# A decoder step on one core: twelve output-projection tiles multiplied as six pairs with seven block products, sample tokens kept transposed, loops unrolled, attention buffers in one shared block

## The diff under test

- Output tiles 2 to 13 are taken in six pairs. A pair's weights and the activations are each seen as 2 x 2 blocks (two feature tiles by two halves of the input features; two halves of the input features by two halves of the tokens). Seven products of sums of blocks (`PRODUCTS`) stand for the eight plain block products.
- The sums of activations (T1 to T4) are formed once, by VectorE, and split into hi and lo by ScalarE and VectorE. The sums of weights (S1 to S4) are formed by VectorE for each pair, and each of the seven left operands is split as weights were before. The products are put together by ScalarE (one copy) and VectorE (seven additions) for each pair.
- The residual is loaded later, by columns; the final norm's weights are loaded earlier, into the memory keys' place.
- The sample tokens are handled in transposed form from start to end: their residual add is done by GpSimd, with no transpose for each tile.
- Two tiles instead of three are done in two passes, with the token half that holds the sample tokens first.
- The two loops of the plan are unrolled. The attention buffers share one block of memory with the T operands.

```diff
-TWICE = 3
-Y_BLOCKS = ((0, 1, 2, 3, 4), (0, 1), (2, 3, 4))
+TWICE = 2
+FIRST_PAIRED, LAST_PAIRED = 2, KT - TWICE - 1
+Y_BLOCKS = ((0, 1, 2, 3), (2, 3), (0, 1))
+Y_COLS = ((0, TOK), (2 * P, TOK), (0, 2 * P))
...
+PRODUCTS = (("A11", "B11"), ("A12", "B21"), ("S2", "T2"), ("S1", "T1"), ("S3", "T3"), ("S4", "B22"), ("A22", "T4"))
+HALF_KT = KT // 2
...
+    while n < N_TILES:
+        kind, e, c = TILES[n]
+        paired = kind == "y" and c == 0 and FIRST_PAIRED <= e <= LAST_PAIRED
+        out.append((n, n + 1) if paired else (n,))
...
+SUMS_AT = (("S1", 0, -1), ("S2", 0, 0), ("S1", 1, 0), ("S2", 1, 1), ("S3", 0, 3), ("S3", 1, 4), ("S4", 0, 5), ("S4", 1, 6))
+SUM_SLOT = {"S1": 0, "S3": 0, "S2": 2, "S4": 2}
...
+def Y_NAT_AT(n):
+    e = TILES[n][1]
+    if e < FIRST_PAIRED:
+        return IN_END + (11, 16)[e]
+    if UNIT_OF[n] not in PAIR_AT or e > LAST_PAIRED - 2:
+        return DONE[n] + 1
+    return DONE[n] + (7 if e % 2 else 4)
+
+T_ADDS = ((2, -7), (4, -6), (5, -5), (3, -4), (6, 1), (0, 1), (1, 2), (7, 2))
+T_SPLITS = tuple((t, half) for t in (2, 1, 3, 4) for half in range(2))
+
...
-PER_TURN = 8
-LOOPS = {4 * FIRST_IN + 8: 3, IN_END + 8: (KT - TWICE - 2) // 2}
...
+        arena = sb("arena", [P, 8 * HALF_KT * HALF])
...
+        t_hi = {t: operand(f"t{t}_hi", 2 * t - 2, F32R) for t in range(1, 5)}
+        t_lo = {t: operand(f"t{t}_lo", 2 * t - 1, F32R) for t in range(1, 5)}
+        t_raw = {t: operand(f"t{t}_raw", place, F32) for t, place in ((1, 4), (3, 5), (2, 6), (4, 7))}
...
+        w_sum = sb("w_sum", [P, 4, 4 * P])
...
-                if IN_END - 2 <= s <= IN_END + 1:
-
-                    i = s - (IN_END - 2)
-                    sp.wait_ge(s_clo, 4 * i + 4)
-                    sp.dma_start(nat[:, i, :], x_t[i]).then_inc(s_res[i], 16)
-                if s == IN_END + 2:
-                    sp.dma_start(y_s_nat, xs).then_inc(s_res[4], 16)
-                    sp.wait_ge(s_unit, len(order))
+                if s == IN_END + 3:
+                    sp.wait_ge(s_tadd, len(T_ADDS))
+                    sp.wait_ge(s_clo, KT)
+                    for i in range(4):
+                        cols = slice(512 * i, 512 * (i + 1))
+                        sp.dma_start(nat[:, :, cols], x_t.rearrange("t p f -> p t f")[:, :, cols]).then_inc(s_res[i], 16)
...
+            def product(q):
+                u, o = OPS[q]
+                k = PAIR_AT[u]
+                p, i = divmod(o, 2)
+                out = product_out(k, p)
+                pe.wait_ge(s_lo, q + 1)
+                if i == 0:
+                    wait_bank(u, p)
+                b = PRODUCTS[p][1]
+                if b[0] == "T":
+                    t = int(b[1])
+                    if k == 0:
+                        pe.wait_ge(s_tlo, T_SPLITS.index((t, i)) + 1)
+                    right_hi, right_lo = (x[:, 4 * i:4 * i + 4, :] for x in (t_hi[t], t_lo[t]))
+                else:
+                    first = (HALF_KT if b[1] == "2" else 0) + 4 * i
+                    cols = slice(HALF, TOK) if b[2] == "2" else slice(0, HALF)
+                    right_hi, right_lo = (x[:, first:first + 4, cols] for x in (act_hi, act_lo))
+                hi, lo = w_hi[:, q % SPLIT_RING, :], w_lo[:, q % SPLIT_RING, :]
+                for j in range(4):
+                    w = slice(j * P, (j + 1) * P)
+                    for m, (lhs, rhs) in enumerate(((hi, right_hi), (hi, right_lo), (lo, right_hi))):
+                        last = nc.tensor.matmul(out, lhs[:, w], rhs[:, j, :], start=(i == 0 and j == 0 and m == 0),
+                                                stop=(i == 1 and j == 3 and m == 2))
+                last.then_inc(s_quarter, 1)
+            def turn_ready(use):
                 if use["tb"] >= 1:
...
+            def part_copy(k):
+                act.wait_ge(s_quarter, START[PAIRS_OF_TILES[k]] + 2)
+                if k == 0:
+                    act.wait_ge(s_kout, 16 * len(NAT_K))
+                else:
+                    act.wait_ge(s_pdve, 7 * (k - 1) + 2)
+                nc.scalar.activation(part[:, 0, :], product_out(k, 0), ACT.Copy).then_inc(s_pact, 1)
+
...
+            def operand_hi(j):
+                t, half = T_SPLITS[j]
+                if j == 0:
...
+                nc.scalar.activation(t_hi[t][:, kts, :], t_raw[t][:, kts, :], ACT.Copy).then_inc(s_thi, 1)
...
+            def weight_sum(k, j):
+                name, i, _ = SUMS_AT[j]
+                before = len(SUMS_AT) * k
+                raw = {w: LOAD_OF_RAW[k, w, i] for w in ("A11", "A12", "A21", "A22")}
+                s1, s2 = w_sum[:, SUM_SLOT["S1"] + i, :], w_sum[:, SUM_SLOT["S2"] + i, :]
+                if name == "S3":
+                    dve.wait_ge(s_sum, before + SUM_TURN["S2", i] + 1)
+                    dve.wait_ge(s_lo, SPLIT_AT[k, "S1", i] + 1)
+                if name == "S4":
+                    dve.wait_ge(s_lo, SPLIT_AT[k, "S2", i] + 1)
+                if k and name in ("S1", "S2"):
+                    dve.wait_ge(s_lo, SPLIT_AT[k - 1, "S3" if name == "S1" else "S4", i] + 1)
+                if name == "S1":
+                    last = nc.vector.tensor_tensor(s1, wait_raw(dve, raw["A21"]), wait_raw(dve, raw["A22"]), ALU.add)
+                if name == "S2":
+                    dve.wait_ge(s_sum, before + SUM_TURN["S1", i] + 1)
+                    last = nc.vector.tensor_tensor(s2, s1, wait_raw(dve, raw["A11"]), ALU.subtract)
+                if name == "S3":
+                    last = nc.vector.tensor_tensor(s1, wait_raw(dve, raw["A11"]), wait_raw(dve, raw["A21"]), ALU.subtract)
+                if name == "S4":
+                    dve.wait_ge(s_sum, before + SUM_TURN["S2", i] + 1)
+                    last = nc.vector.tensor_tensor(s2, wait_raw(dve, raw["A12"]), s2, ALU.subtract)
+                last.then_inc(s_sum, 1)
+            def part_out(k, p):
+                u = PAIRS_OF_TILES[k]
+                first, second = UNITS_OF_TILES[u]
+                c1, U, X = (part[:, i, :] for i in range(3))
+                out = product_out(k, p)
+                dve.wait_ge(s_quarter, START[u] + 2 * p + 2)
+                if p == 1:
+                    dve.wait_ge(s_pact, k + 1)
+                    wait_tall(dve, first)
+                    nc.vector.tensor_tensor(tall[:, 0, 0:HALF], out, c1, ALU.add).then_inc(s_pdve, 1)
+                if p == 2:
+                    nc.vector.tensor_tensor(U, out, c1, ALU.add).then_inc(s_pdve, 1)
+                if p == 3:
+                    dve.wait_ge(s_pdve, 7 * k + 2)
+                    nc.vector.tensor_tensor(X, out, U, ALU.add).then_inc(s_pdve, 1)
+                if p == 4:
+                    nc.vector.tensor_tensor(U, out, U, ALU.add).then_inc(s_pdve, 1)
+                    dve.wait_ge(s_pdve, 7 * k + 4)
+                    wait_tall(dve, second)
+                    nc.vector.tensor_tensor(tall[:, 1, HALF:TOK], product_out(k, 3), U, ALU.add).then_inc(s_pdve, 1)
+                if p == 5:
+                    nc.vector.tensor_tensor(tall[:, 0, HALF:TOK], out, X, ALU.add).then_inc(s_pdve, 1)
+                if p == 6:
+                    nc.vector.tensor_tensor(tall[:, 1, 0:HALF], out, U, ALU.add).then_inc(s_pdve, 1)
+            def operand_add(j):
+                kt = T_ADDS[j][0]
+                if j == 0:
+                    dve.wait_ge(s_fin, 3)
+                if kt < H:
+                    dve.wait_ge(s_ofree, USE["C", LAST_STEP["dil", kt]]["ob"] + 1)
+                if kt < 2:
+                    dve.wait_ge(s_ofull, USE["C", LAST_STEP["dil", 3]]["ob"] + 1)
+                b11, b12 = cat_t[:, kt, 0:HALF], cat_t[:, kt, HALF:TOK]
+                b21, b22 = cat_t[:, HALF_KT + kt, 0:HALF], cat_t[:, HALF_KT + kt, HALF:TOK]
+                t1, t2, t3, t4 = (t_raw[t][:, kt, :] for t in (1, 2, 3, 4))
+                if kt >= H:
+                    dve.wait_ge(s_gated, kt - H + 1)
+                nc.vector.tensor_tensor(t1, b12, b11, ALU.subtract).then_inc(s_tsum, 1)
+                nc.vector.tensor_tensor(t3, b22, b12, ALU.subtract)
+                dve.wait_ge(s_tsum, 2 * j + 1)
+                nc.vector.tensor_tensor(t2, b22, t1, ALU.subtract).then_inc(s_tsum, 1)
+                dve.wait_ge(s_tsum, 2 * j + 2)
+                nc.vector.tensor_tensor(t4, b21, t2, ALU.subtract).then_inc(s_tadd, 1)
+            def operand_lo(j):
+                t, half = T_SPLITS[j]
+                kts = slice(4 * half, 4 * half + 4)
+                dve.wait_ge(s_thi, j + 1)
+                nc.vector.tensor_tensor(t_lo[t][:, kts, :], t_raw[t][:, kts, :], t_hi[t][:, kts, :].bitcast(F32),
+                                        ALU.subtract).then_inc(s_tlo, 1)
 
...
+            def y_sample_add(n):
+                e = TILES[n][1]
+                wait_tile(pool, n)
+                nc.gpsimd.tensor_tensor(ys_T[:, e, :], tall[:, e % 2, SAMPLE], xs_T[:, e, :], ALU.add).then_inc(s_ys, 1)
...
-                if s in LOOPS:
-                    with pe.Fori(0, LOOPS[s]) as turn:
```

(168 more changed lines are left out.)

570 lines of the change are left out of this document (340 added, 230 removed).

## What the kernel has to compute

```python
def gated_merge(od, gd, ow, gw, om, gm, g_sub, lam_init, w_out, dtype):
    B, S = gd.shape[:2]
    od = rms_norm(od, g_sub) * (1.0 - lam_init)
    cat = jnp.concatenate([
        od.reshape(B, S, W_DIFF) * jax.nn.silu(gd),
        ow.reshape(B, S, W_DIL) * jax.nn.silu(gw),
        om.reshape(B, S, W_MEM) * jax.nn.silu(gm)], axis=-1).astype(dtype)
    return jnp.einsum('bse,ed->bsd', cat, w_out)
...
    hp = rms_norm(yp, g_norm[l])
    qd, kd, vd, gd, qw, kw, vw, gw, qm, gm = split_projection(hp, w_in[l])
    od = diff_attn_prompt(qd, kd, vd, lam, slopes_diff)
    ow = dilated_prompt(qw, kw, vw, slopes_dil)
    mk, mv = memory_kv(mem_prompt, g_mem_norm[l], w_mem_kv[l])
    om = memory_attn(qm, mk, mv)
    yp = yp + gated_merge(od, gd, ow, gw, om, gm, g_subln[l], lam_init, w_out[l], yp.dtype)
...
y_prompt = rms_norm(yp, g_final)
y_sample = rms_norm(ys, g_final)
```

## The kernel as it stood

| | before |
|---|---|
| three runs, us | 1065.92, 1068.11, 1068.65 (median 1068.11) |
| span of the profiled execution, us | 1066.7 |
| PE busy | 1019.0 us, 96% |
| VectorE (DVE) busy | 658.2 us, 62% |
| ScalarE (ACT) busy | 442.0 us, 41% |
| matmuls by the projections' line (L786) | 7296 |
| HBM traffic over the span | 192 GB/s |

### One profiled run, no edit

The page is one execution under the profiler, slowest core; times in us unless marked ns, Lnnn a source line. Parts: engine busy times, 40 slices in busy tenths (PEclk is TensorE's granted clock), DMA queues, the critical chain, the costliest instruction groups (busy, mean ns, idle before and its releaser), DMA issues.

```text
span 1066.7 us, 24338 instructions
## 1 busy us (share of the span) xinstructions
PE 1019.0 (96%) x8229; PEld 996.6 (93%) x8229; DVE 658.2 (62%) x2566; ACT 442.0 (41%) x1191; POOL 40.3 (4%) x108
## 2 busy tenths in 40 slices
PE   4999999999999999999999999979999999999995
PEld 3999999999998999989999989978999999999994
DVE  4673222777788878678786757558776463333354
ACT  5873222223332323343344542314666454433454
POOL 0100000000000000000000000000000200000000
PEclk9999999999999999999999999999999999999998
DMA  8964333989887888767776659888763283232254
GB/s 236 278 186 116 90 88 89 278 258 292 256 240 207 267 261 242 225 202 234 216 216 212 208 169 284 225 253 256 220 210 108 64 282 107 87 100 87 81 148 161
DMA packets 262670, 206.34 MB, mean 193 GB/s; under 512 B 17482, under 2 KB 218634, under 8 KB 260618
## 3 DMA queue, kind: packets, MB, share of 16 engines
q1 hardware_dynamic: 262562, 204.99, 64.3%
HBM read 193.18 MB, written 11.76 MB: 192 GB/s over the span
## 4 chain that ended last, share of the span: by engine, by line
PE 83%; DMA 6%; DVE 5%; issue 2%; ACT 2%; SPq 1%; POOL 0%; DVEq 0%; POOLq 0%; ACTq 0%
PE z L786 72%; DMA pages<-in_cache_mem_k_dram 3%; DMA pages<-in_cache_k_win_dram 2%; DVE pages L1371 2%; PE t_ps L808 2%; PE s_ps L827 1%; PE o_ps L864 1%; DVE w_lo L1270 1%; PE s_ps L752 1%; PE t_ps L854 1%; PE s_ps L832 1%; PE o_ps L869 1%; DMA cat<-in_mem_prompt_dram 1%; PE o_ps L913 1%; DMA pages<-in_cache_v_diff_dram 1%
## 5 line engine op out<-in xcount | busy, mean ns | idle before, releaser
L786 PE MATMUL z<-act_hi,w_hi 128*128 128x260 f32 (+2 forms) x2432 | 528.6, 291 | 9.0 <-DVE w_lo L1270 8.7
L786 PE MATMUL z<-act_hi,w_lo 128*128 128x260 f32 (+2 forms) x2432 | 508.4, 283 | 0.0
L786 PE MATMUL z<-act_lo,w_hi 128*128 128x260 f32 (+2 forms) x2432 | 507.4, 283 | 0.0
L786 PEld LDWEIGHTS z<-act_hi,w_hi 128*128 128x128 f32 x2432 | 385.0, 189 | 15.2 <-DVE w_lo L1270 7.9
L786 PEld LDWEIGHTS z<-act_lo,w_hi 128*128 128x128 f32 x2432 | 383.6, 189 | 0.0
L786 PEld LDWEIGHTS z<-act_hi,w_lo 128*128 128x128 f32 x2432 | 383.0, 189 | 0.0
L1270 DVE TENSOR_TENSOR w_lo<-w_raw,w_hi 128x512 fp32r<-128x512 f32 x332 | 226.6, 688 | 203.6 <-ACT w_hi L1007 203.0
L1007 ACT ACTIVATE w_hi<-w_raw 128x512 fp32r<-128x512 f32 x332 | 205.0, 626 | 243.4 <-PE z L786 211.4
L1371 DVE CUSTOM_DVE_ANT_0 pages<-pages,q_bc 128x128 f32<-128x128 f32 x640 | 144.4, 286 | 48.3 <-DMA pages<-in_cache_k_win_dram 19.3
L1400 DVE SCALAR_TENSOR_TENSOR v_acc<-pages,dec_a,v_acc 128x256 f32<-128x256 f32 x224 | 93.9, 479 | 1.8 <-DMA pages<-in_cache_v_diff_dram 1.7
L1112 ACT ACTIVATE probs<-probs,st_n 128x128 f32<-128x128 f32 (+3 forms) x48 | 26.8, 559 | 88.4 <-DVE st_n L1310 88.1
(11 more groups left out here) (170 smaller groups left out, 711.1 us busy)
## 6 DMA issues: line engine op xcount, KB each, us to landing
w_raw<-in_w_in_dram SPq DMA_DIRECT2D x224, 256.0 KB, 4.2
pages<-in_cache_k_diff_dram SPq DMA_DIRECT2D x128, 256.0 KB, 4.5
pages<-in_cache_v_diff_dram SPq DMA_DIRECT2D x128, 256.0 KB, 3.6
w_raw<-in_w_out_dram SPq DMA_DIRECT2D x76, 256.0 KB, 2.9
w_raw<-in_w_mem_kv_dram SPq DMA_DIRECT2D x32, 256.0 KB, 4.8
cat<-in_x_prompt_dram SPq DMA_DIRECT2D x8, 1024.0 KB, 7.7
q_bc<-q_rows_dram SPq DMA_DIRECT2D x32, 256.0 KB, 6.6
pages<-in_cache_mem_k_dram SPq DMA_DIRECT2D x16, 256.0 KB, 6.8
```

What stands on the lines that cost most here:

```text
L786: last = nc.tensor.matmul(zb[:, bank, 0:b - a], lhs[:, w], rhs[:, kt, a:b], start=(kt == 0 and m == 0), stop=(kt == KT - 1 and m == 2))
```

## Measured

The edit cost 0.6% of the run time.

| | before | after |
|---|---|---|
| median of the runs, us | 1067.01 (4 runs, 1065.07 to 1068.65) | 1074.04 (4 runs, 1073.57 to 1074.35) |
| span of the profiled execution, us | 1066.7 | 1072.4 |
| PE busy, us | 1019.0 (96%) | 1006.5 (94%) |
| VectorE busy, us | 658.2 (62%) | 734.0 (68%) |
| ScalarE busy, us | 442.0 (41%) | 456.2 (43%) |

The ratio of after to before is 1.006, with a 95% interval of 1.0046 to 1.0074: the kernel became slower. TensorE has 144 matmuls fewer and is busy for 12.5 us less, yet the span is 5.7 us longer, so it must stand idle for some 18 us more.

The account below looks back on a forecast made before the run. The prediction took TensorE to bound the output projection, busy for all 30 of 30 us: 1068.1 - 19.7 saved + 3 for stalls = 1051.4 us. It predicted 1051.5 us (1046 to 1060 us).

Parts of the forecast that it names:

- saving on TensorE: Output projection: 17.5 us from fewer matmuls in six pairs, 1.8 us sample transposes, 0.4 us last tile; gross 19.7 us.
- stops of TensorE: Output projection: TensorE waiting for VectorE in the pairs and before the first pair, together 3 us, estimated.
- The saving on TensorE in the pairs: Output projection: a pair goes from 192 to 168 matmuls, saving 2.9 us, 17.5 us for six pairs.
- VectorE's load: In a pair: splits, weight sums, additions, residual adds and norm multiplications, about 20 us of 21.2 us.
- I expect small stalls: In the pairs: splits only three short slots ahead make TensorE wait slightly; part of the 3 us.
- The rival that the prediction named: In the pairs: sum-to-matmul chain makes VectorE the limit, 25 us a pair, kernel about 1073 us; slower had chance 0.04.
- Before the first pair stops were expected: Before the first pair: VectorE gets some 20 us more over fifteen slots, so TensorE waits; part of the 3 us.
- a gain of 2.2 us: Output projection outside the pairs: sample's transposes go, 1.8 us, and last tile squares one block fewer, 0.4 us.

## Afterwards

### Why the prediction was wrong

The prediction said 1051.5 us; the kernel took 1074.04 us against 1067.01 before. It was made of a saving on TensorE, 19.7 us, and stops of TensorE, 3 us. A pair here is two output tiles multiplied by seven block products in place of eight.

- The saving on TensorE in the pairs was right. The prediction had reckoned 21.2 us of TensorE for a pair; with the stops gone a pair took 21.00 us, against 24.1 us for two tiles before.
- VectorE's load was about right: some 20 us forecast, 18.8 us measured in a pair. And the forecast that this much work leaves TensorE fed was right, too: in a kernel with the same work in another order VectorE was busy for 18.7 of 21.0 us and TensorE did not wait in any pair after the first.
- The step that failed is "I expect small stalls", with 3 us for the stops in the pairs and ahead of them. Six pairs took 147.2 us; six times 21.0 is 126.0, so 21.2 us were lost, nearly all by stops, more than the 18.6 us that the pairs save (six times 24.1 - 21.0). The prediction had seen that weights are ready only three short slots ahead, but the 3 us were not worked out from that; the one thing added up was VectorE's work. What decides is the time by which each engine has the next weights ready, through all that stands ahead in its program.
- The main cause of the slowdown: in the pairs ScalarE's next weight rounding stands behind the squares of a finished tile, and those behind VectorE's residual add, which comes late because VectorE has just formed weight sums. ScalarE idles for up to 2.1 us, squares for 1.7 us, and only then rounds; TensorE stops for 0.8 to 1.75 us, twice a pair (once for 2.2 us in the first). With the squares taken one block a slot behind the roundings, nothing else changed, the six pairs took 129.6 us instead of 147.2, which is 17.6 of the 21.2 us, no stop was left from the second pair on, and the kernel took 1056.86 us (ratio 0.9884 to the kernel before, interval 0.9858 to 0.9911): in that order the change makes the kernel faster. With the squares in one stretch but one slot later it took 1057.56 us (ratio 0.9914 on another chip).
- The rival that the prediction named had the right chain but not the right reason. It spoke of sums, roundings, splits and matmuls with VectorE as the limit and a pair at 25 us; measured were 23.8 to 24.1 us after the first, with VectorE idle for 5 of 23.8. That its 1073 us for the kernel lies near the measured 1074.04 us is luck: at 25 us a pair the six would have taken 150 us, and they took 147.2; 3.1 us came in at the last two tiles instead, which it did not count. VectorE's sums do take part: with them cut to an eighth of their width in five pairs, and the squares where they were, the stops there went as well, but for one of 0.2 us, and the kernel took 1061.5 us; its results are not the reference's. With both edits a pair still took 21.0 us. Each half of the cause is needed; neither is a limit by itself.
- Before the first pair stops were expected because of the sums of activations. None came there: TensorE was busy for all of 860 to 880 us, with VectorE at 19.2 of 20 us. But the last of that work reached into the first pair, where a weight block lasts for 12 matmuls instead of 24, and there TensorE did stop for it: 1.35 us, at a matmul whose weight split stood in VectorE's program behind two splits of activation sums (2.39 us). So this step was right in kind, and the place was later than said. The first pair took 27.6 us, and 24.1 us with the squares moved, the 1.35 us stop still in it. Some 3 us stay; apart from that stop there are three of 0.2 to 0.5 us. In front of the last two VectorE waited 0.57 us for a weight load that took 10.63 us, where the median of these loads was 3.2 us; it was under way with the 4 MB of the residual. That these 4 MB delayed it was argued, not tried; in the kernel before, a load under way with them took 11.6 us, and TensorE did not stop.
- The rest of the change was counted as a gain of 2.2 us. Without pairs the kernel took 1069.93 us (ratio 1.0014, interval 1.0001 to 1.0027): the sample's transposes did go, 0.2 us for two tiles, but about as much came back elsewhere. The last 192 matmuls took 24.1 us before, 25.6 us without pairs, and 27.2 us in the kernel after and with the squares moved alike. In the last two there is a stop of 1.5 us behind the squares of the last pair's first tile, which stayed where they were; in all but the kernel before there are stops of 0.7 and 0.4 us in front of two small operations of TensorE for the sample tokens' norm. The parts were not run one by one. The output projection also begins 1.4 us later, and 1.2 us of that is there by the 385th matmul, at 79.7 us against 78.5. In the traces of the five changed variants this matmul began at 79.8 to 81.7 us, so the delay seems to come with the change, but there is one trace of the kernel before alone, and the traces differ by 2 us among themselves; what part of the change does it stays open.

### What to carry to other kernels

When work is taken from the limiting engine and given to its suppliers, slots get shorter and a lead counted in slots shrinks with them: three slots were some 8.7 us for plain tiles (72 matmuls of 0.12 us) and 4.4 us for products. Don't weigh only each supplier's sum of work; follow one operand through every queue, and look for a wait on another engine that has the next operand behind it. Work that feeds nothing soon, such as a norm's squares, belongs behind the supply of that slot, a slot or more after what it waits for.

### What the runs showed of the hardware

- VectorE held TensorE fed while busy for 18.7 of 21.0 us, a steady 89%, with operations of 0.4 to 0.7 us and semaphore waits between them.
- GpSimd's power did not take the same time each time: the two of 128 x 2 values took 1.24 and 0.70 us, the two of 128 x 8 values 1.65 and 2.56 us. The longer ones were in the chain that ended last.
- Matmuls with new weights every time kept their pace: with the squares moved the chain has one piece of 108 of them in 12.95 us, 0.12 us each for 260 columns, at a granted clock of 1.00.
